# One step of a hybrid encoder layer: 32-token tiles in the sample's delta chunk, sample heads in pairs, the residual parked in pieces, TensorE's output stage without a loop

## What was changed

- In the sample's delta chunk, tiles are cut to the 32 tokens that exist: square tiles become 32 x 32 a head, and tiles of tokens by channels take 32 partitions.
- In the attention, the four sample heads are taken in pairs: two jobs in place of four, each with the scores of two heads, one transpose round and one output tile of 8 x 32 columns in place of four of 32. Their queries have a buffer of their own, and keys and values of a pair come in one transfer of 1 MB each.
- x is stored in four pieces of 1.1 MB, behind the first four units of the last routed stretch of the hidden stage, and no longer in one transfer of 4.5 MB ahead of the stage's first load.
- TensorE's program of the output stage has all 16 pairs one after the other, with constants in place of the loop's register.

```diff
             sp.wait_ge(q_stored[s], 16 * KT + PRIME)
         sp.dma_start(keys[:], a["keys"]).then_inc(keys_loaded, 16)
         load_queries(0)
-        sp.dma_start(x_s, x[:]).then_inc(x_parked, 16)
         def routed(t, *following):
             for m in range(STRETCH):
                 hidden_sp(sp, 0, STRETCH, t, m)
@@ -1448,6 +1447,9 @@
         routed(NCH - 2, G1)
         for m in range(STRETCH):
             hidden_sp(sp, 0, STRETCH, NCH - 1, m)
+            if m < 4:
+                at = slice(KT // 4 * m, KT // 4 * (m + 1))
+                sp.dma_start(x_s[:, at], x[:, at]).then_inc(x_parked, 16)
             if m == STRETCH - 1:
                 sp.wait_ge(slots_kept, 1)
                 for s in range(PACK):
@@ -1535,7 +1537,7 @@
             dve_route(dve, NCH - 1 - which, chain, kept_as=which)
         dve.wait_ge(slots_kept, 2)
         dve.wait_ge(slots_taken, NCH + PRIME)
-        dve.wait_ge(x_parked, 16 + X_LOADED)
+        dve.wait_ge(x_parked, 16 * 4 + X_LOADED)
         with dve.Fori(0, TCH // 2) as c:
             for s in (0, 1):
                 dve_chunk_of_table(dve, c * 2 + s, s, c)
@@ -1815,7 +1817,8 @@
             pe.wait_ge(squares_summed, KT * (b + 1) + (squares_before + PRIME))
             nc.tensor.matmul(FINAL_SUM[b], ones, sumsq[:, WIDTH[b]], start=True, stop=True).then_inc(total_ready, 1)
 
-        pairs(pe, pair_pe)
+        for i in range(END + 1):
+            pair_pe(pe, i, i % CYCLE, i == END)
         for w in range(VU):
             n = 2 * VU + w
...
 
         eng.wait_ge(q[name], c * (2 * LEVELS - 4) + (2 * l + b - 3))
 
-    def part(ap, l, side):
-
-        return ap.rearrange("p (m two s) -> p m two s", two=2, s=1 << l)[:, :, side]
-
-    def joined(h, l):
+    def square(t, b, w):
+
+        return flat(t, b) if w == P else t[0:w, heads[b], 0:w]
+
+    def by_token(t, b, w):
+
+        return t[0:w, heads[b]]
+
+    def part(t, h, l, side, w):
 
         if isinstance(h, slice):
-            at, n = P * h.start, 256
-        else:
-            at, n = P * HH * (h // HH) + P // 2 * (h % HH), P // 2
-        return SLOT[A_][:, at:at + n].rearrange("p (m s) -> p m s", s=1 << l)
+            if w == P:
...
+                return t[:, h].rearrange("p h n -> p (h n)").rearrange("p (m two s) -> p m two s", two=2, s=1 << l)[:, :, side]
+            return t[0:w, h, 0:w].rearrange("p h (m two s) -> p h m two s", two=2, s=1 << l)[:, :, :, side]
+        return t[0:w, h, 0:w].rearrange("p (m two s) -> p m two s", two=2, s=1 << l)[:, :, side]
+
+    def joined(h, l, w):
+
+        if isinstance(h, slice):
+            if w == P:
+                return SLOT[A_][:, P * h.start:P * h.start + 256].rearrange("p (m s) -> p m s", s=1 << l)
+            return psum(A_)[0:w, h, 0:w // 2].rearrange("p h (m s) -> p h m s", s=1 << l)
+        at = P * HH * (h // HH) + P // 2 * (h % HH) if w == P else P * h
+        return SLOT[A_][0:w, at:at + w // 2].rearrange("p (m s) -> p m s", s=1 << l)
 
     def fill_unit(c, p):
...
@@ -2054,14 +2069,15 @@
         elif l == 5:
             pe_gamma(pe, c)
 
-    def pe_chunk(pe, c, levels, width, ahead, S):
+    def pe_chunk(pe, c, levels, w, ahead, S):
+        to = slice(0, w)
         pe.wait_ge(s_updated, c * 2 + PRIME)
         for b in (0, 1):
             ready(pe, "normed", c, b)
             for h in heads_of(b):
-                nc.tensor.matmul(psum(D_)[:, h], kn[:, h], kn[:, h], start=True, stop=True)
+                nc.tensor.matmul(psum(D_)[to, h, to], kn[:, h, to], kn[:, h, to], start=True, stop=True)
             for h in heads_of(b):
-                ins = nc.tensor.matmul(psum(A_)[:, h], kn[:, h], qn[:, h], start=True, stop=True)
+                ins = nc.tensor.matmul(psum(A_)[to, h, to], kn[:, h, to], qn[:, h, to], start=True, stop=True)
             ins.then_inc(q["scores"], 1)
         if ahead:
...
             ready(pe, "vnat_done", c, b)
             for h in heads_of(b):
-                ins = nc.tensor.matmul(psum(C_)[:, h], kn[:, h], S[:, h], start=True, stop=True)
+                ins = nc.tensor.matmul(psum(C_)[to, h], kn[:, h, to], S[:, h], start=True, stop=True)
             ins.then_inc(q["ks"], 1)
...
@@ -2097,12 +2113,12 @@
                 if l == 1:
                     ready(pe, "kdec_done", c, b)
                 for h in heads_of(b):
-                    ins = nc.tensor.matmul(psum(D_)[:, h], A[:, h], Tt[:, h], start=True, stop=True)
+                    ins = nc.tensor.matmul(psum(D_)[to, h, to], A[to, h, to], Tt[to, h, to], start=True, stop=True)
                 ins.then_inc(q["level_p"], 1)
             if l > 1:
                 for b in (0, 1):
                     for h in heads_of(b):
-                        ins = nc.tensor.transpose(psum(A_)[:, h], Tt[:, h], ident)
+                        ins = nc.tensor.transpose(psum(A_)[to, h, to], Tt[to, h, to], ident[to, to])
                     ins.then_inc(q["block_turned"], 1)
             if ahead:
...
         for b in (0, 1):
             ready(pe, "vn_copied", c, b)
             ready(pe, "qdec_done", c, b)
             for h in heads_of(b):
-                nc.tensor.matmul(psum(A_)[:, h], S[:, h], qdec[:, h], start=True, stop=False)
-                nc.tensor.matmul(psum(A_)[:, h], vnew[:, h], attm[:, h], start=False, stop=True)
+                nc.tensor.matmul(psum(A_)[:, h, to], S[:, h], qdec[:, h, to], start=True, stop=False)
+                nc.tensor.matmul(psum(A_)[:, h, to], vnew[to, h], attm[to, h, to], start=False, stop=True)
             for h in heads_of(b):
-                ins = nc.tensor.matmul(psum(D_)[:, h], kdec[:, h], vnew[:, h], start=True, stop=True)
+                ins = nc.tensor.matmul(psum(D_)[:, h], kdec[to, h], vnew[to, h], start=True, stop=True)
             ins.then_inc(q["outs"], 1)
         for b in (0, 1):
             ready(pe, "sqo", c, b)
-            nc.tensor.matmul(only(psum(C_), b, width), ones, only(sq, b, width), start=True, stop=True).then_inc(q["sso"], 1)
+            nc.tensor.matmul(only(psum(C_), b, w), ones, only(sq, b, w), start=True, stop=True).then_inc(q["sso"], 1)
 
     eps = vecs[:, V_EPS:V_EPS + 1]
...
@@ -2232,49 +2248,52 @@
             nc.vector.scalar_tensor_tensor(flat(qn, b), flat(qc, b), float(P) ** -0.5, flat(sq, b), ALU.mult, ALU.mult)
             tt(flat(kn, b), flat(kc, b), flat(rr, b), ALU.mult).then_inc(q["normed"], 1)
 
-    def dve_chunk(dve, c, chain, levels, width, ahead, S):
+    def dve_chunk(dve, c, chain, levels, w, ahead, S):
+        to = slice(0, w)
+        over = lambda ap, n: ap[to].unsqueeze(2).broadcast_to([w, HH, n])
+        each = lambda ap: ap[to, to].unsqueeze(1).broadcast_to([w, HH, w])
         for b in (0, 1):
             hs = heads[b]
             ready(dve, "scores", c, b)
-            chain.link(tt(A[:, hs], psum(D_)[:, hs], bc_in(cols(beta, c, b)), ALU.mult))
+            chain.link(tt(A[to, hs, to], psum(D_)[to, hs, to], over(cols(beta, c, b), w), ALU.mult))
             ready(dve, "exps", c, b)
-            tt(flat(A, b), flat(A, b), flat(dA, b), ALU.mult).then_inc(q["decayed"], 1)
-        for b in (0, 1):
-            tt(flat(att, b), bank(A_, b), flat(dB, b), ALU.mult).then_inc(q["att_done"], 1)
+            tt(square(A, b, w), square(A, b, w), square(dA, b, w), ALU.mult).then_inc(q["decayed"], 1)
+        for b in (0, 1):
+            tt(square(att, b, w), square(psum(A_), b, w), square(dB, b, w), ALU.mult).then_inc(q["att_done"], 1)
         for b in (0, 1):
             hs = heads[b]
             ready(dve, "turned", c, b)
-            tt(kdec[:, hs], psum(D_)[:, hs], bc_in(kscale[:, hs]), ALU.mult).then_inc(q["kdec_done"], 1)
+            tt(kdec[to, hs], psum(D_)[to, hs], over(kscale[:, hs], P), ALU.mult).then_inc(q["kdec_done"], 1)
         for b in (0, 1):
             level(dve, "level_x", c, 0, b)
-            tt(Tt[:, heads[b]], bc_h(ident), psum(A_)[:, heads[b]], ALU.subtract).then_inc(q["level_t"], 1)
+            tt(Tt[to, heads[b], to], each(ident), psum(A_)[to, heads[b], to], ALU.subtract).then_inc(q["level_t"], 1)
         if ahead:
...
     def pool_spread(pool, c):
 
         nc.gpsimd.tensor_tensor(grows[:], ones.unsqueeze(1).broadcast_to([P, HEADS, P]),
                                 gcol[:, bass.ds(c * HEADS, HEADS)].unsqueeze(2).broadcast_to([P, HEADS, P]), ALU.mult).then_inc(q["spread"], 1)
 
-    def pool_chunk(pool, c, ahead):
+    def pool_chunk(pool, c, w, ahead):
+        to = slice(0, w)
         for b in (0, 1):
             hs = heads[b]
             ready(pool, "decayed", c, b)
-            nc.gpsimd.tensor_tensor(L[:, hs], A[:, hs], bc_h(consts[:, C_LEV:C_LEV + P]), ALU.mult).then_inc(q["level_l"], 1)
+            nc.gpsimd.tensor_tensor(L[to, hs, to], A[to, hs, to], consts[to, C_LEV:C_LEV + w].unsqueeze(1).broadcast_to([w, HH, w]), ALU.mult).then_inc(q["level_l"], 1)
         pool.wait_ge(q["level_p"], c * (2 * LEVELS - 2) + 4)
         for b in (0, 1):
```

(106 more changed lines are left out.)

43 lines of the change are left out of this document (23 added, 20 removed).

## The program it belongs to

```python
SEQ, DEC_SEQ, D_MODEL, N_MEM, MEM_HEADS, DN_HEADS = 512, 32, 2048, 256, 4, 8
...
def _gated_delta_chunked(q, k, v, g, beta, S0):
    ...
    decay = jnp.exp(jnp.where(tril, gam[..., :, None] - gam[..., None, :], -jnp.inf))
    kb = k * beta[..., None]
    A = jnp.where(strict, jnp.einsum('bhntd,bhnsd->bhnts', kb, k) * decay, 0.0)
    lhs = A + jnp.eye(CHUNK, dtype=A.dtype)
    rhs = jnp.concatenate([v * beta[..., None], kb * jnp.exp(gam)[..., None]], axis=-1)
    sol = lax.linalg.triangular_solve(lhs, rhs, left_side=True, lower=True)
    u_val, w_k = sol[..., :d], sol[..., d:]
    att = jnp.einsum('bhntd,bhnsd->bhnts', q, k) * decay
    ...
    def step(S, inp):
        uc, wc, ac, qc, kc, gc = inp
        v_new = uc - jnp.einsum('bhtk,bhkv->bhtv', wc, S)
        o = jnp.einsum('bhtk,bhkv->bhtv', qc, S) + jnp.einsum('bhts,bhsv->bhtv', ac, v_new)
        S = S * gc[..., None, None] + jnp.einsum('bhtk,bhtv->bhkv', kc, v_new)
        return S, o

def _mem_attend(h, mk, mv, w_mq, w_mo):
    ...
    s = jnp.einsum('blhd,bmhd->bhlm', q, mk).astype(jnp.float32) * (MEM_HEAD_DIM ** -0.5)
    p = jax.nn.softmax(s, axis=-1).astype(mv.dtype)
    o = jnp.einsum('bhlm,bmhd->blhd', p, mv).reshape(B, L, D_MODEL)
    return jnp.einsum('bld,de->ble', o, w_mo)

def _layer(x, pool_hist, conv_hist, S0, mem_k, mem_v, start, lw):
    ...
    x = x + jnp.einsum('ble,ed->bld', jnp.concatenate([pool_out, dn_out], axis=-1), w_out)
    x = x + _mem_attend(_rmsnorm(x, norm_xattn), mem_k, mem_v, w_mq, w_mo)
    x = x + _peer(_rmsnorm(x, norm_ffn), w_pq, sub_keys, u_experts, v_experts)
```

## Baseline

| | us |
|---|---|
| median of 3 runs | 4611.9 |
| lowest, highest | 4605.55, 4613.1 |
| the profiled execution, its own time | 4607.59 |
| its span in the profile | 4605.8 |

### Profiler output for the unedited kernel

One profiled execution on the slowest core, in us unless ns is written; L12 is line 12 of the kernel. 1 busy time (PEld: TensorE's weight loads), 2 busy tenths in 40 slices (PEclk: granted clock), 3 DMA queues, 4 the chain that ended last, 5 costly groups with the idle time before them and its releaser, 6 DMA issues. The chain is left out here.

```text
span 4605.8 us, 80207 instructions
## 1 busy us (share of the span) xinstructions
PE 4500.4 (98%) x32774; PEld 4419.4 (96%) x32774; DVE 2560.3 (56%) x3539; ACT 1195.6 (26%) x1267; POOL 1565.5 (34%) x732
## 2 busy tenths in 40 slices
PE   8999999989999999999999999999999999999998
PEld 8999898989996999999999999999999999999998
DVE  4445556552323233655677777600007888988895
ACT  4222344432212221222221211121213222222223
POOL 0000001021000100333343333333337878787763
PEclk9999999999999999999999999999999999999999
DMA  3243434355673566645446556665448889888883
GB/s 139 93 151 120 143 122 130 108 173 172 193 224 117 177 191 194 209 149 159 153 157 190 182 176 186 184 206 181 150 151 313 347 324 352 334 328 347 312 326 140
DMA packets 520147, 921.26 MB, mean 200 GB/s; under 512 B 33072, under 2 KB 408240, under 8 KB 446256
## 3 DMA queue, kind: packets, MB, share of 16 engines
q1 hardware_dynamic: 221488, 616.81, 38.0%
q10 hardware_dynamic: 270336, 134.25, 10.7%
q0 software_dynamic: 28160, 167.87, 9.2%
HBM read 820.28 MB, written 232.72 MB: 229 GB/s over the span
## 5 line engine op out<-in xcount | busy, mean ns | idle before, releaser
L255 PE MATMUL pu<-xhi,whi 128*128 128x272 f32 x7456 | 1548.8, 289 | 34.4 <-DVE xlo L487 12.5
L255 PE MATMUL pu<-xhi,wlo 128*128 128x272 f32 x7456 | 1545.5, 289 | 0.0
L255 PE MATMUL pu<-xlo,whi 128*128 128x272 f32 x7456 | 1540.1, 288 | 0.0
L255 PEld LDWEIGHTS pu<-xhi,whi 128*128 128x128 f32 x7456 | 1175.0, 189 | 38.6 <-issue 22.0
L255 PEld LDWEIGHTS pu<-xlo,whi 128*128 128x128 f32 x7456 | 1174.4, 189 | 0.0
L255 PEld LDWEIGHTS pu<-xhi,wlo 128*128 128x128 f32 x7456 | 1167.1, 189 | 0.0
L239 ACT CAST whi<-raw 128x2048 fp32r<-128x2048 f32 x397 | 757.2, 1907 | 1364.8 <-PE pm L255 729.3
L244 POOL TENSOR_TENSOR wlo<-raw,whi 128x2048 fp32r<-128x2048 f32 x128 | 611.3, 4776 | 1185.3 <-ACT whi L239 1185.3
L244 DVE TENSOR_TENSOR wlo<-raw,whi 128x2048 fp32r<-128x2048 f32 x269 | 688.9, 2561 | 465.9 <-ACT whi L239 458.0
L255 PE MATMUL pu<-chi,whi 128*128 128x384 f32 (+1 forms) x1056 | 356.8, 338 | 27.5 <-DVE wlo L244 8.5
L1253 ACT ACTIVATE h_out<-pu 128x544 f32<-128x544 f32 x128 | 80.1, 626 | 1105.9 <-PE pu L255 1105.9
(11 more groups left out here) (318 smaller groups left out, 4731.4 us busy)
## 6 DMA issues: line engine op xcount, KB each, us to landing
raw<-units SPq DMA_DIRECT2D x397, 1024.0 KB, 5.0
v_rows<-units ACTq DMA_DIRECT2D x512, 256.0 KB, 6.8
h_s<-h_out SPq DMA_DIRECT2D x128, 272.0 KB, 3.9
gate_s<-table SPq DMA_DIRECT2D x12, 2048.0 KB, 9.5
coef_in<-h_s SPq DMA_DIRECT2D x64, 384.0 KB, 8.9
gate_in<-gate_s SPq DMA_DIRECT2D x64, 384.0 KB, 6.6
x<-xT SPq DMA_DIRECT2D x8, 1088.0 KB, 7.0
q_s<-q_out SPq DMA_DIRECT2D x32, 272.0 KB, 4.8
```

The costliest lines, as they stand in the source:

```text
L255: ins = nc.tensor.matmul(out, w, xs[b][m == 1], start=(first and n == 0 and m == 0), stop=(last and n == len(terms) - 1 and m == 2))
```

## Measured

New time over old: 0.9921, so faster.

| | before | after |
|---|---|---|
| median (us) | 4612.5 (4 runs, 4605.55 to 4615.81) | 4575.87 (4 runs, 4574.06 to 4578.16) |
| the profiled execution, its own time | 4607.59 | 4578.16 |
| its span | 4605.8 | 4576.1 |

After over before is 0.9921, with a 95% interval of 0.9909 to 0.9933: 36.6 us faster by the medians. In the experiments the kernel before is given by its fast runs: one of 14 took 4913.3 us at a lower clock and is left out. Each ratio comes with its 95% interval; it can differ by up to 0.0008 from the ratio of the two medians, which lies inside the interval each time.

A forecast was written before the change was run, and what follows sets the result against it. The prediction took TensorE, busy 98% of the span, to be last in every stretch touched. Its terms, 11.5 + 7 + 8 + 13.5 - 2 = 38 us off, gave 4574 us, range 4562 to 4592 us.

The forecast's parts named there:

- Output stage: TensorE's loop in the output stage: three jumps back and slow products behind them cost 13.5 us; VectorE takes 2 us back.
- Store of x: Opening of the hidden stage: TensorE's 7.2 us wait for wlo, behind the 4.5 MB store, goes; 8 us off.
- The way in which the change could have been slower: Four stores each hold up a raw load some 7 us beyond slack, output stage gains nothing: about 4622 us, chance slower 0.03.
- Delta chunk: Sample's delta chunk with smaller tiles: 2.5 us off before the levels, 8 off the four levels, 1 behind: 11.5 us.
- Sample heads: Sample heads in the attention: two of four rounds and a 1.7 us wait for a key load go: 7 us net.

## Looking back

### Why the prediction was right in its sum and wrong in several of its terms

**The main cause.** The kernel became 36.6 us faster (ratio 0.9921, interval 0.9909 to 0.9933) because TensorE, the last engine in every stage, lost two kinds of pause: those at the jumps back of its loop in the output stage, which is the largest part, and the one behind the store of x. With its loop of the output stage written out alone, the kernel before went from 4611.4 to 4594.3 us (ratio 0.9956, 0.9941 to 0.9971). With the store of x in pieces alone it went to 4604.1 us (0.9982, 0.9972 to 0.9991). Together these are 24.5 of the 36.6 us by medians, and 27.7 of 35.4 us by the stages' lengths in the traces. The small tiles and the paired heads gave the rest, 2.9 and 4.8 us in the traces. The paired heads were not run alone; their share is read from the traces only.

**Output stage: forecast 11.5 us, measured 16 to 19.** The forecast counted three jumps back of the loop, each with an idle gap and slower products behind it, and took back 2 us because VectorE is busy for 90% of this stage. The step was right in kind: each jump back left TensorE idle for 3.2 to 3.8 us, and the first products behind it started 0.32 us apart and not 0.17. It was mis-sized by the 2 us taken back, and by what the one trace of before held. With the loop the stage took 832.2, 835.4 and 838.0 us in three traces, without it 815.7 to 816.8 us in five. TensorE's waits between the stage's start and 4100 us fell from 16.7 us to 5.1. VectorE was no new limit: without the loop, TensorE's waits in that stretch for wlo, the low part of the weights, went from 3.9 to 1.6 us. That fits a VectorE which each pause of TensorE had also set back, but this was not shown apart.

Waits of TensorE in the kernel before, in the output stage until 4100 us:

```profile
PE pu L255 <- issue: 6.6, 2, 3.4
PE pu L255 <- DVE clo L1635: 6.2, 5, 3.2
PE pu L255 <- DVE wlo L244: 3.9, 10, 1.1
```

**Store of x: forecast 8 us, measured 7.4 by medians and 8.9 in the stage.** The forecast was that a load of weights (1 MB, "raw") stands in the queue behind the 4.5 MB store when the hidden stage opens, and that four smaller stores behind later loads are hidden. The loads of weights between 1800 and 1920 us, in the kernel before and in the changed one:

```profile
DMA to landing us min/median/max: 5.0/7.5/17.9
```

```profile
DMA to landing us min/median/max: 5.1/8.1/12.2
```

The slowest took 17.9 us from issue to landing, and 12.2 us with the store gone from there. The new place costs nothing that TensorE feels: the loads of weights around the pieces land in 8.1 us (median, 8.5 at most), and between 2200 and 2420 us TensorE has no wait. The way in which the change could have been slower, by four stores that each hold up a load for longer than the time of one unit (12.5 us), didn't come about.

**Delta chunk: forecast 11.5 us, measured 2.9. This step failed.** The forecast took 2.5 us off ahead of the levels, 8 off the levels and 1 off what stands behind them, and it took the clock as given. Up to the end of the levels it was right: in the profiled executions of before and after, from VectorE's first A to vn, the 16 products behind the levels, it is 17.5 us now and was 29.1, or 11.6 less. VectorE has 16.4 us of work between the first A and the output projection, where it had 27.2. Behind the levels, 9.2 us were lost in place of 1 won: from vn to the output projection it is 21.9 us and was 12.6. Before, the clock stood at 1.00 until 975 us; with tiles of 32 it falls to half some 10 to 13 us after the chunk's first small product and stays there to its end. The chunk before and after, in stretches of 5 us (PE, PEld, DVE, ACT and POOL busy, granted clock, DMA share, GB/s):

```profile
945.00:950.00 5.00, 4.65 (x42) 4.46 (x41) 3.89 (x8) 0.00 (x0) 0.00 (x0) 1.00 0.96 397
...
965.00:970.00 5.00, 5.00 (x46) 5.00 (x46) 0.84 (x2) 1.17 (x2) 0.00 (x0) 1.00 0.00 0
```

The same stretches of the changed kernel:

```profile
945.00:950.00 5.00, 2.93 (x51) 2.64 (x49) 4.14 (x10) 0.47 (x2) 1.62 (x2) 0.50 0.95 400
...
965.00:970.00 5.00, 5.00 (x20) 4.33 (x19) 0.69 (x1) 0.45 (x2) 0.00 (x0) 0.50 0.00 0
```

The timeline of TensorE, vn in the kernel before:

```profile
966.22 2.00 PE L2123 MATMUL pm<-resid,Tt 128*128 128x128 f32 x16
```

And in the changed kernel, vn and the sums of squares behind the outputs:

```profile
955.86 3.59 PE L2139 MATMUL pm<-resid,Tt 32*32 32x128 f32 x16
...
972.12 1.40 PE L2152 MATMUL pm<-sq,consts 128*128 128x128 f32 x4
```

At the lower of the clock's two levels (1.2 in place of 2.4 GHz) vn took 3.59 us, and 1.90 at the upper with the same tiles, in a run with ten products added in the chunk's waits and the last outputs on 128 columns. The outputs behind it, from the first product of the state with qdec to that of the sums of squares, took 12.7 us (959.4 to 972.1) and 5.4 before (968.1 to 973.5). These two alone are 9 us, about what was missing. The Trainium skill, "TensorE: Matmul & The Clock Gate", part 1, says that the clock is set by how busy TensorE has been recently, and that activity releases the throttle. Here TensorE counts as busy for 5.00 of 5 us while the clock is at 0.50, so busy time in a profile doesn't tell whether the clock will rise. What the engine did just before the fall was products over 32 rows and transposes of 32 by 32 tiles. Nine added products of 128 rows by 512 columns in its waits kept the clock up for most of the levels, but took the time that they won (4575.9 us). Large products put back on 128 columns, still over 32 rows, did not keep it, and the kernel took 4583.0 us. Why the clock falls stays open: whether the rows or the small transposes among them decide was not separated.

**Sample heads: forecast 7 us, measured 4.8 (2.6 between the profiled executions of before and after).** The forecast was that two of four rounds of work and hand-over go, and with them a wait for a load of keys, and it took the clock as given here too. The rounds and the wait did go, but the clock again took a share. In the changed kernel the 32 products of the second pair took 7.04 us and those of the first 4.68, at the same shape. With the attention as it was before, the clock is uneven here as well: one and the same group of 16 products took 2.21 us in one trace and 3.62 us in another, and the attention 90.0 to 94.4 us.

The timeline of the changed kernel, the two groups of products of the sample's attention:

```profile
1443.55 4.68 PE L2558 MATMUL pu<-pT,vs 128*128 128x32 f32 x32 [0.35 <-ACT pT L2610]
...
1449.15 7.04 PE L2558 MATMUL pu<-pT,vs 128*128 128x32 f32 x32 [0.35 <-ACT pT L2610]
```

**The sum.** Forecast 38 us and 4574 us, measured 36.6 us and 4575.87 us. That it came so close is luck, because two errors met: 11 us too much for the delta chunk and the heads, 8 us too little for the output and hidden stages as the mean over several traces has them.

### What to carry to other kernels

Where TensorE is last in every stage, look for the places in which it waits for nothing that another engine owes it, such as a loop's jump back or a load behind a long store in the same queue, and multiply each by how often it comes. Before small tiles are counted as saved time, price what stays at TensorE's lower clock: a chunk whose square tiles went from 128 by 128 to 32 by 32 took 39.4 us in place of 41.8, because the clock halved for the last 30 us of it. And compare stages over several traces: in one trace of the kernel before the output stage was 3 to 6 us shorter than in two others of the same code.

### What the runs showed of the hardware that had not been expected

- The granted clock was 0.50 for more than 20 us on end while TensorE was busy for up to 5.00 of every 5 us; the 16 products of vn, 32 by 32 against 128 columns, took 3.59 us there and 1.90 us at the upper level.
- A jump back of TensorE's loop, with some 1150 matrix products in its body, cost 3.2 to 3.8 us each time, and leaving the loop downward cost nothing that shows (no wait of TensorE between 4285 and 4312 us).
- The 16 products of A by Tt in a level of the inversion, over 32 rows, took 3.78 us with 128 columns at the lower clock and 1.06 us with 32.
